# Weight units cast for two or three tiles before they are kept, a reordered opening, and a finer wait for squares

**Trace summary.** One profiled execution on the slowest core, in us unless ns is written; L12 is line 12 of the kernel. 1 busy time (PEld: TensorE's weight loads), 2 busy tenths in 40 slices (PEclk: granted clock), 3 DMA queues, 4 the chain that ended last, 5 costly groups with the idle time before them and its releaser, 6 DMA issues.

```text
span 1512.5 us, 25335 instructions; the slowest of 8 cores (1505.3 to 1512.5 us)
## 1 busy us (share of the span) xinstructions
PE 1411.9 (93%) x8036; PEld 677.6 (45%) x8036; DVE 892.0 (59%) x1738; ACT 891.3 (59%) x1327; POOL 574.4 (38%) x484
## 2 busy tenths in 40 slices
PE   4868977799999999999999999999999999999996
PEld 2523444344554445444454445444454445544442
DVE  3655585454684557655585556754585556844742
ACT  3175644646667467756658376755658466755751
POOL 0001344522464334622355234632346223622751
PEclk9978998999999999999999999999999999999998
DMA  9899889876699967945687547945677556845642
GB/s 192 158 215 274 175 185 242 189 137 177 190 247 244 251 186 246 258 136 177 206 236 217 163 144 242 265 133 194 188 239 227 154 168 197 256 133 168 200 130 75
DMA packets 151138, 295.54 MB, mean 195 GB/s; under 512 B 6496, under 2 KB 47584, under 8 KB 148832
## 3 DMA queue, kind: packets, MB, share of 16 engines
q1 hardware_dynamic: 123792, 251.70, 54.1%
q0 software_dynamic: 17424, 29.36, 13.7%
q10 hardware_dynamic: 9792, 12.86, 3.7%
HBM read 265.31 MB, written 45.09 MB: 205 GB/s over the span
## 4 chain that ended last, share of the span: by engine, by line
PE 71%; DMA 9%; ACT 6%; DVE 5%; issue 5%; POOL 3%; ACTq 1%; DVEq 0%; SPq 0%; POOLq 0%
PE ps L577 28%; PE ps L601 16%; PE ps L505 11%; PE ps L563 7%; DMA cu<-vt 4%; PE ps L513 3%; PE ps L544 3%; DMA ring<-wup 2%; PE ps L484 2%; DMA kept<-ring 2%; POOL sym L1069 1%; DVE vb L884 1%; POOL g L1023 1%; DVE acc L992 1%; ACT acc L765 1%
## 5 line engine op out<-in xcount | busy, mean ns | idle before, releaser
L577 PE MATMUL ps<-sym,ring 128*128 128x512 bf16 x2816 | 637.1, 383 | 23.1 <-DVE uh L997 11.0
L577 PEld LDWEIGHTS ps<-sym,ring 128*128 128x128 bf16 x2816 | 274.0, 98 | 354.6 <-issue 38.8
L1087 POOL TENSOR_TENSOR acc<-acc,bb 128x511 f32<-128x511 f32 x176 | 223.4, 1269 | 513.4 <-DVE acc L994 513.3
L601 PE MATMUL ps<-g,ring 128*128 128x512 bf16 x1408 | 311.7, 382 | 0.7 <-DVE uh L997 0.7
L760 ACT ACTIVATE acc<-ps,vecs_s 128x512 f32<-128x512 f32 x176 | 136.7, 777 | 268.3 <-PE ps L577 254.8
L989 DVE SCALAR_TENSOR_TENSOR acc<-ps,vecs_s,acc 128x510 f32<-128x510 f32 x176 | 131.4, 747 | 216.7 <-ACT bb L762 212.9
L1023 POOL TENSOR_TENSOR g<-acc 128x512 bf16<-128x512 f32 x176 | 226.7, 1290 | 0.0
L601 PEld LDWEIGHTS ps<-g,ring 128*128 128x128 bf16 x1408 | 138.5, 98 | 169.6 <-issue 6.1
L1069 POOL TENSOR_TENSOR sym<-acc 128x512 bf16<-128x512 f32 x76 | 95.4, 1270 | 230.0 <-ACT acc L624 230.0
L505 PE MATMUL ps<-y,ring 128*128 128x512 bf16 x768 | 176.5, 384 | 0.0
L624 ACT ACTIVATE acc<-xb 128x512 f32<-128x512 f32 x152 | 88.0, 623 | 135.2 <-DVE xb L960 78.0
(11 more groups left out here) (111 smaller groups left out, 1175.7 us busy)
## 6 DMA issues: line engine op xcount, KB each, us to landing
ring<-kept SPq DMA_DIRECT2D x119, 1024.0 KB, 6.3
ring<-kept SPq DMA_DIRECT2D x48, 704.0 KB, 4.4
ring<-kept SPq DMA_DIRECT2D x24, 1152.0 KB, 8.3
kept<-ring SPq DMA_DIRECT2D x17, 1024.0 KB, 14.7
xb<-xt SPq DMA_DIRECT2D x16, 1024.0 KB, 8.7
out<-xb SPq DMA_DIRECT2D x32, 512.0 KB, 3.2
ring<-wup POOLq DMA_DIRECT2D x11, 1024.0 KB, 16.9
ring<-wdn POOLq DMA_DIRECT2D x16, 704.0 KB, 13.2
```

Source lines behind the costliest of these rows:

```text
L577: i = e.matmul(o, sv[:, k, col:col + 128], y[:, k, :], start=k == 0, stop=k == KD - 1)
L601: ins = e.matmul(o, rv[:, c, i * 128:(i + 1) * 128], g[:, 11 * h + c, :], start=h == 0 and c == 0, stop=h == 1 and c == 10)
L1087: e.tensor_tensor(out=ag[:, 1:TT], in0=ag[:, 1:TT], in1=bbuf[q % 2][:, 0:TT - 1], op=ALU.add).then_inc(p_add, 1)
```

**Starting point.**

| what | before |
|---|---|
| time, median of 3 runs (lowest to highest) | 1510.12 us (1509.6 to 1511.61) |
| profiled execution: its time / span of its slowest core | 1514.05 us / 1512.5 us (core 3) |
| TensorE busy / VectorE / ScalarE / GpSimd | 93% / 59% / 59% / 38% |
| matmuls of the up units (L577), of the down units (L601) | 637.1 us, 311.7 us |
| DMA queue of the other transfers / of the casts, share of the span | 54.1% / 13.7% |
| GpSimd, waiting in L1040 for `kept<-ring`, 120 to 346 us | 42.2 us, 5 times, longest 24.5 us |
| TensorE granted clock, 80 to 120 us / 900 to 1510 us | 0.79 / 0.99 |

**Reference program.**

```python
def reference(x, ...):
    y = rms_norm(h, mix_norm_g)
    z = y @ w_in + b_in                       # 2048 columns: a_val, a_gate, b_u, b_v
    a = a_val * sigmoid(a_gate)
    a = causal_dwconv(a, conv_w, conv_b)      # width 31, per channel
    out_a = silu(layer_norm(a))
    u = gelu(b_u)
    v = layer_norm(gelu(b_v))                 # blocks of 128 positions, 8 heads of 64 channels
    sp = einsum("hts,bnshd->bnthd", tril(w_s), v) + b_s
    out_b = u * sp
    h = h + concat([out_a, out_b]) @ w_out
    up = causal_dwconv(rms_norm(h, ffn_norm_g) @ w_up, conv_f_w, conv_f_b)   # width 3, 2 x 2816
    gate, val = split(up)
    h = h + (silu(gate) * val) @ w_down
    return rms_norm(h, final_norm_g)
```

**Patch.** Up units 5 to 10 are cast in passes 1 and 2 and kept in pass 2; down units are cast in passes 1 to 3 and kept in pass 3. In the opening the spatial product S stands ahead of the projection U; for tile 1 its scaling and bias go into a buffer of their own (`mba`), and the product with gelu(u) comes after the convolution's layer norm. The convolution's operands for its layer norm have their own buffer there (`yc1`), and two of the DMA groups are split between two engines' queues. A pair of squares that goes through the `acc` buffers waits for the gate that last used its buffer, instead of for all gates of the pass.

```diff
-    return "cast" if m == 1 or (m == 2 and u >= U_DN) else "load"
+    return "cast" if m <= kept_at(u) else "load"
 def kept_at(u):
-    return 2 if u >= U_DN else 1
+    return 2 if U_UP + 5 <= u < U_DN or u >= U_CV else 3 if u >= U_DN else 1
...
-    p += [("U", m, c) for m in both for c in range(4)] + [("gel", 0, (), range(4)), ("gel", 1, (), range(4))]
     p += [("rs", c) for c in range(4)]
-    p += [("S", m, c) for m in both for c in range(4)] + [("mb", m, c) for m in both for c in range(4)]
-    p += [("ylc", 1, range(4)), ("ME", 1), ("lna", 1), ("ylc", 0, range(4)), ("ME", 0), ("ra", 1)]
-    p += [("lnb", 1, range(4)), ("sil", 1)]
+    p += [("S", m, c) for m in (1, 0) for c in range(4)] + [("mba", 1, c) for c in range(4)]
+    p += [("U", 0, c) for c in range(4)] + [("gel", 0, (), range(4))] + [("mb", 0, c) for c in range(4)]
+    p += [("U", 1, c) for c in range(3)] + [("ylc", 1, range(4)), ("ME", 1), ("U", 1, 3), ("lna", 1)]
+    p += [("gel", 1, (), range(4)), ("ylc", 0, range(4)), ("ME", 0), ("ra", 1)]
+    p += [("lnb", 1, range(4)), ("sil", 1)] + [("mb", 1, c) for c in range(4)]
...
+    ffn_of = lambda s, m: {"sq1": m - 2, "sq2": m - 1, "sq3": m}[s]
+    first_pair = {}
+    for (s, m, _), n in pair_no.items():
+        first_pair.setdefault(ffn_of(s, m), n)
+    def pair_place(s, m, k):
+        n = pair_no[s, m, k // 2]
+        return n, NFC * ffn_of(s, m) + n - first_pair[ffn_of(s, m)]
...
+        s1 = [xbuf[0][:, 6, :], xbuf[0][:, 7, :], th[0][:], th[1][:]]
+        yc1 = g[:, 3:11, :]
...
             def square(s, m, k, in_):
-                n = pair_no[s, m, k // 2]
+                n, place = pair_place(s, m, k)
                 if k % 2 == 0:
-                    e.wait_ge(p_g, NFC * {"sq1": m - 2, "sq2": m - 1, "sq3": m}[s])
-                    if n >= NSET:
+                    if n - first_pair[ffn_of(s, m)] < NSET:
+                        e.wait_ge(p_g, place - NSET + 1)
+                    else:
                         e.wait_ge(p_sq, n - NSET + 1)
-                i = e.activation(out=acc[n % NSET][:, k % 2, :], in_=in_, func=AF.Square)
+                i = e.activation(out=acc[place % NSET][:, k % 2, :], in_=in_, func=AF.Square)
...
                 elif s == "ylc":
                     if it[2][0] == 0:
                         e.wait_ge(*((s_bkh, 64) if m == 0 else (s_bk, 64 * m)))
-                        e.wait_ge(pe_u, 4 * m + 4)
-                        e.wait_ge(pe_b, n_v(m, 0 if m == 0 else 3))
+                        if m < 2:
+                            e.wait_ge(pe_c, 8)
+                        else:
+                            e.wait_ge(pe_u, 4 * m + 4)
+                            e.wait_ge(pe_b, n_v(m, 3))
...
+                elif s == "mba":
+                    c = it[2]
+                    e.wait_ge(pe_s, n_s(m, c))
+                    if c == 0:
+                        e.wait_ge(d_bsb, 4)
+                    e.scalar_tensor_tensor(out=s1[c].rearrange("p (b t) -> p b t", t=128),
+                                           in0=ps[:, bank_no[("S", m, c, 0)], :].rearrange("p (b t) -> p b t", t=128),
+                                           scalar=vcol(C_LBG + c), in1=bsb[:, c:c + 1, :].to_broadcast([128, 4, 128]),
+                                           op0=ALU.mult, op1=ALU.add).then_inc(d_ma, 1)
                 elif s == "mb":
                     c = it[2]
+                    if m == 1:
+                        e.wait_ge(a_gu, 4 * m + c + 1)
+                        e.wait_ge(d_ma, c + 1)
+                        e.tensor_tensor(out=mx[:, 4 + c, :], in0=s1[c], in1=gu1[:, c, :], op=ALU.mult).then_inc(d_mb, 1)
+                        continue
```

More of the change, by code:

```diff
@@ L266, in n_o, with n_s @@
     return 8 * n_ln(m) + k + 1
+def n_s(m, c):
+    return 4 * n_ln(m) + c + 1
 def n_pair(f, j):
@@ L389, in build_nc @@
                                                 sem("d_fin"))
-        d_a, d_vt, d_bag, d_vl, d_mb = sem("d_a"), sem("d_vt"), sem("d_bag"), sem("d_vl"), sem("d_mb")
+        d_a, d_vt, d_bag, d_vl, d_ma, d_mb = (sem("d_a"), sem("d_vt"), sem("d_bag"), sem("d_vl"), sem("d_ma"),
+                                              sem("d_mb"))
         d_cw, d_cc, d_hc, d_var, d_ln, d_xa = (sem("d_cw"), sem("d_cc"), sem("d_hc"), sem("d_var"), sem("d_ln"),
@@ L413, in build_nc @@
         gu_of = lambda m: guh if m == 0 else gu1 if m == 1 else cu
-        yc_of = lambda m: ych if m == 0 else y1
+        yc_of = lambda m: ych if m == 0 else yc1 if m == 1 else y1
         mx_of = lambda m: mxh if m == 0 else mx
@@ L518, in pe @@
                     e.wait_ge(d_vl, m + 1)
-                    o = bank(b0, d_mb, 4 * m + c + 1)
+                    o = bank(b0, *((d_ma, c + 1) if m == 1 else (d_mb, 4 * m + c + 1)))
                     t0 = 124 if m == 0 else 0
@@ L662, in act @@
                         e.wait_ge(d_a, n_a(m, c) - 2)
+                    if m == 2 and c == 0:
+                        e.wait_ge(d_mb, 8)
                     e.activation(out=th[c % 2][:, 0:na(m)], in_=ps[:, bank_no[("G", m, c, 0)], 0:na(m)],
@@ L681, in act @@
                         e.wait_ge(pe_c, 4 * m)
-                    for q in range(4):
+                    for q in range(0, 4, 2) if m == 1 else range(4):
                         e.dma_start(out=aph[:, q, :, :], in_=a[32 * q:32 * q + 32, :, :, :]).then_inc(s_ain, 16)
-                elif s == "bk":
+                elif s == "bk" and m > 0:
                     e.wait_ge(d_cc, n_cv(m, 3))
@@ L687, in act @@
                         e.wait_ge(d_mb, 4 * m + 4)
[L688 to L692, removed]
+                    for q in range(0, 4, 2) if m == 1 else range(4):
+                        e.dma_start(out=cuc[32 * q:32 * q + 32, :, :, :], in_=vtc[:, q, :, :]).then_inc(s_bk, 16)
                 elif s == "ylc":
@@ L825, in dve @@
                     e.wait_ge(a_r1, m + 1)
-                    if m >= 2:
+                    if m == 2:
+                        e.wait_ge(pe_u, 8)
+                        e.wait_ge(pe_b, n_v(1, 3))
+                    elif m > 2:
                         e.wait_ge(pe_me, m)
@@ L886, in dve @@
                     i.then_inc(d_vl, 1)
+                elif s == "mba":
[7 more added lines that the diff above has]
+                                           op0=ALU.mult, op1=ALU.add).then_inc(d_ma, 1)
                 elif s == "mb":
                     c = it[2]
-                    e.wait_ge(pe_s, 4 * m + c + 1)
+                    if m == 1:
[3 more added lines that the diff above has]
+                        continue
+                    e.wait_ge(pe_s, n_s(m, c))
                     e.wait_ge(a_gu, 4 * m + c + 1)
                     pp = ps[:, bank_no[("S", m, c, 0)], 0:no(m)]
-                    if m == 0 and c == 0:
-                        e.wait_ge(d_bsb, 4)
                     if m == 0:
@@ L1066, in pool @@
                         if k % 2 == 0 and (s, m, k // 2) in pair_no:
-                            n = pair_no[s, m, k // 2]
+                            n, place = pair_place(s, m, k)
                             e.wait_ge(a_qp, n + 1)
-                            e.tensor_tensor(out=(mx if s == "sq3" else sq)[:, k // 2, :], in0=acc[n % NSET][:, 0, :],
-                                            in1=acc[n % NSET][:, 1, :], op=ALU.add).then_inc(p_sq, 1)
+                            e.tensor_tensor(out=(mx if s == "sq3" else sq)[:, k // 2, :], in0=acc[place % NSET][:, 0, :],
+                                            in1=acc[place % NSET][:, 1, :], op=ALU.add).then_inc(p_sq, 1)
                 elif s == "rstd":
@@ L1158, in sp @@
                 elif s == "ain" and m == 1:
+                    e.wait_ge(d_a, n_a(1, 3))
+                    for q in range(1, 4, 2):
+                        e.dma_start(out=aph[:, q, :, :], in_=a[32 * q:32 * q + 32, :, :, :]).then_inc(s_ain, 16)
                     e.wait_ge(s_ain, 64)
+                elif s == "bk" and m == 1:
+                    e.wait_ge(d_cc, n_cv(1, 3))
+                    for q in range(1, 4, 2):
+                        e.dma_start(out=cuc[32 * q:32 * q + 32, :, :, :], in_=vtc[:, q, :, :]).then_inc(s_bk, 16)
+                elif s == "bk" and m == 0:
+                    e.wait_ge(d_cc, n_cv(0, 3))
+                    for q in range(4):
+                        e.dma_start(out=cuh_t[32 * q:32 * q + 32, :, :], in_=cvh_t[:, q, :]).then_inc(s_bkh, 16)
                 elif s == "keep":
```

**Outcome.** New time over old: 1.0159, so slower.

The changed kernel takes 1535.61 us (median of four executions) against 1510.86 us. The ratio is 1.0159, 95% interval 1.0139 to 1.0179: slower by some 24 us, where 12 us less were forecast. The profiled execution took 1533.26 us, its slowest core 1531.4 us (1512.5 before); the one profiled before, 1514.05 us, was above its median, so the two spans differ by 18.9 us only.

What follows compares the result with a forecast made beforehand. The prediction took weight traffic to hold up the first pass over the FFN, where the change acts. It summed first pass -17, second +12, third +2, opening -3 and squares -6 to -12 us, so 1498 us, range 1483 to 1512 us.

Steps and rivals of the forecast that it cites:

- the loss in pass 2: Second pass: six up units cast and kept, less eight down units not kept, net 27 us DMA time; 12 us lost.
- the ring runs ahead, and a later slack takes part: Second pass: reason given for counting only 12 us lost of the net 27 us of added DMA time.
- the gain in pass 1: First pass: six up units no longer kept free 19 us of DMA time; 17 us counted as gained.
- the opening: Opening: four spatial products and U off the chain give about 6 us, part taken back by casts; 3 us gained.
- the squares: Squares not waiting for the last gate's 1.3 us save that about six times, of 13.8 us waited; 6 us gained.
- lost to the clock: First pass, 200 to 280 us: some 9 us lost to the clock, counted beside 20.5 us idle towards the 17 us gain.
- strongest way to the other side: Second pass: GpSimd blocks on kept copies, full 27 us lost, opening gives nothing, 1514 us; slower by over 0.2%: 0.18.
- the third pass: Third pass: casts and keeps the down units over slack; 2 us lost.

Runs made afterwards that it cites:

- the one reordering that was tried: Changed kernel with tile 4's load of x three places earlier in the plan, same bytes and casts: 1536.83 us, 1.0156 of the kernel before.

**Why the prediction was wrong.**

The main cause of the slowdown is shown: it is the bytes that the six up units' casts and copies out move in the second pass. Pass 2 took 174.9 us before and 203.6 us after, and 171.6 us with the six up units alone kept in pass 1 again. With the copies cut to a quarter it took 188.2 us, with the casts cut to a quarter 183.8 us, with both 173.5 us, in the same order of issues and waits; that last kernel took 1505.82 us against the changed kernel's 1535.61. A transfer of a quarter also ends sooner and shortens the waits behind it, so these runs don't part the engines' time from the waits that pass it on.

Two terms of the sum failed, and together they make most of the miss. The first is the loss in pass 2. The prediction worked out net 27 us of added DMA time there, then wrote off more than half ("the ring runs ahead, and a later slack takes part") and counted 12 us. Measured were 28.7 us. Of these 20.7 us are idle time of TensorE, and 8.1 us are the same matmuls taking longer (171.6 us busy before, 179.7 us after) at a granted clock of 0.94 instead of 0.99, a mean over its two levels of 1.2 and 2.4 GHz. That the loss comes so near to the 27 us is partly chance, since the clock has a share in it.

The second is the gain in pass 1. It was counted at 17 us for six fewer copies out; against the kernel with these units kept in pass 1 again it was 3.4 us, in the median of the eight cores (212.0 against 215.4 us from the pass's first up matmul to its end). Together with the opening and the squares, pass 1 ended 7.3 us earlier on the slowest core. Some of the time to be gained was also overstated: 9 us "lost to the clock" is 9% and 13% of the whole two stretches of 40 us, where TensorE was busy 59.5 of 80 us, which makes some 6.5 us.

What the slack did in pass 2 is read from the traces. DMA time is the pass times the mean DMA share, slowest core:

| kernel | pass 2, us | mean DMA share | DMA time, us |
|---|---|---|---|
| before | 174.9 | 0.85 | 149 |
| changed | 203.6 | 0.85 | 173 |
| changed, copies out at a quarter | 188.2 | 0.79 | 149 |
| changed, casts at a quarter | 183.8 | 0.74 | 136 |
| changed, both at a quarter | 173.5 | 0.70 | 121 |
| opening and squares alone | 171.6 | 0.81 | 139 |

The pass as a whole was never full, and its total of DMA time does not set its length: with the casts at a quarter it had less than before and still took 8.9 us longer. What counts is the stretch in which the transfers can run. By the program a cast starts only when TensorE is done with the unit five places back, and where GpSimd's own work lets it. From 360 to 400 us the engines moved data 0.53 of the time (0.65 before), and then from 400 to 500 us at a share of 1.06 (0.94 before), while TensorE stood idle behind casts and tile 4's load of x. That the small ring is what held the casts back was not tried; a sixth slot would show it. The profile before gave a hint: its DMA share was 1.00 from 440 to 480 us and 1.05 from 480 to 520 us, with TensorE idle for 2.4 us and not at all. That was read as room, and it was the edge.

The prediction's strongest way to the other side had the size right (27 us lost in pass 2) and its mechanism only in part. It said that GpSimd would block on the kept copies. GpSimd did wait for them, 19.4 us from 390 to 500 us (13.6 us before, for the down units' copies), but with the copies cut to a quarter that wait was 2.8 us and pass 2 still 13.3 us longer than before. Its time, 1514 us, was too low because it kept the 17 us of pass 1; the terms that it names add up to 1516 us, and 1514 leaves out the 2 us of the third pass.

What bounds pass 1 now is read from the trace and was not tried. The copies did leave: from 240 to 280 us the DMA share fell from 1.07 to 0.88. A cast of 12.3 us and a copy out of 18.3 us are still on the chain of waits, and from 260 us on GpSimd's additions on it follow each other every 4.7 to 5.1 us, as they did before at 4.7 to 5.4 us: VectorE, ScalarE and GpSimd catch up on the up items one by one, and TensorE waits.

The opening was counted at 3 us, from 6 us before deductions. On the slowest core the first up matmul came 0.8 us earlier, and in a kernel with only the new order 0.1 us later. In the median of the eight cores it came 1.4 and 2.0 us earlier, but the slowest core sets the time. The prediction took the four spatial products on VectorE, which stood on the chain, for the bound. ScalarE was just behind them: it had waited only 0.6 us for VectorE when it began the layer norm's root at 89.4 us. After the change the copy back of the convolution's result (`cu<-vt`) held ScalarE until 77.6 us, its eight operands took another 5 us, and gelu of U then came ahead of the root, which began at 90.2 us.

The squares were counted at 6 us and were nearly that. With opening and squares changed and all units kept where they were, the kernel took 1506.07 us (0.9967, 0.9957 to 0.9976), and TensorE's wait for the squares' sums fell from 13.8 to 9.3 us. In the changed kernel that wait shows as 14.9 us only because in pass 2 it held 6.1 us, behind the late load of x.

The third pass was counted at 2 us lost "over slack", and there the slack held. In the changed kernel it took 171.6 us against 172.5 us, though its DMA share rose from 0.71 to 0.83, 20 us more of DMA time; from 640 to 720 us the share was 1.05 and 1.04 with TensorE busy 79.1 of 80 us. With the pass ahead of it relieved, a down unit's cast cost 2.3 us on one core.

All transfers share the engines, so a cast delays others: with the copies out at a quarter, tile 4's load of x, issued by SyncE, landed within 12.3 us beside quartered casts of GpSimd and within 16.1 us beside full ones. The Trainium skill says this in "DMA: Bandwidth & Descriptors", section "Issuing engines are not separate DMA queues": transfers started by different engines end on the same 16 DMA engines and interleave. The trace agrees, with the 12.3 and 16.1 us just given. SyncE's own copies out weighed more: at full size they made it 23.7 us beside quartered casts and 24.7 us beside full ones.

**What to carry to other kernels.**

Where a prefetch ring lets transfers start only a few units ahead, sum the DMA time of the stretch in which they can run, at the price of each kind of transfer there; the mean over the pass misleads (0.85 here, before and after). A share near 1.0 does not by itself cost anything (pass 3 ran 80 us at 1.04 to 1.05 with TensorE busy), but it leaves no room: added DMA time that must fall into such a stretch was paid here about in full. Moving traffic from one saturated pass to another pays only as far as the first pass gets shorter (3.4 of 17 us here), so look in the trace for what would bound it next. When a saturated stretch has a long transfer on its chain, try fewer bytes before another order: here the quartered transfers gave back 15 to 30 us, and the one reordering that was tried nothing.

**What the runs showed of the hardware.**

Per MB landed, a cast from float32 to bf16 took 6.8 to 7.2 us of DMA time, other transfers 3.1 to 3.2 us, in two stretches of two kernels. A load of x, two transfers of 1024 KB issued one behind the other, landed within 12.3 us with casts and copies out of the up units both at a quarter, 16.1 us with the copies alone, 23.7 us with the casts alone and 24.7 us with neither (slowest core of each).
